# Two transformer blocks on one core: remainder and rounded products of block 1's up projection, grouped by kind within a chunk

**Profile.** One profiled execution on the slowest core, in us unless ns is written; L12 is line 12 of the kernel. 1 busy time (PEld: TensorE's weight loads), 2 busy tenths in 40 slices (PEclk: granted clock), 3 DMA queues, 4 the chain that ended last, 5 costly groups with the idle time before them and its releaser, 6 DMA issues.

```text
span 2631.4 us, 35881 instructions
## 1 busy us (share of the span) xinstructions
PE 2604.3 (99%) x12534; PEld 2147.8 (82%) x12534; DVE 1505.6 (57%) x1844; ACT 1300.5 (49%) x1692; POOL 81.1 (3%) x90
## 2 busy tenths in 40 slices
PE   8999999999999999999999999999999999999998
PEld 6777788888888888888887777888888888888886
DVE  5556556777777754455756555456545454544454
ACT  5444445555555543345644465444554445454443
POOL 1000000110111100000000000000000000000000
PEclk9999999999999999999999999999999999999999
DMA  7645555666666565665665544655566666666554
GB/s 219 215 144 151 160 179 172 196 185 188 185 184 187 186 197 192 193 199 189 180 175 152 154 145 147 195 192 184 183 187 190 190 186 190 191 186 207 194 195 145
DMA packets 301397, 479.50 MB, mean 182 GB/s; under 512 B 15314, under 2 KB 123972, under 8 KB 301040
## 3 DMA queue, kind: packets, MB, share of 16 engines
q1 hardware_dynamic: 299680, 471.93, 58.3%
q0 software_dynamic: 1616, 6.20, 0.7%
HBM read 475.96 MB, written 2.10 MB: 182 GB/s over the span
## 4 chain that ended last, share of the span: by engine, by line
PE 97%; DVE 1%; ACT 1%; DMA 0%; issue 0%; ACTq 0%; SPq 0%; DVEq 0%
PE acc L564 24%; PE acc L566 24%; PE acc L565 24%; PE acc L851 12%; PE acc L849 6%; DVE WL L1487 1%; PE tp L592 1%; ACT WH L1072 1%; PE acc L848 1%; PE tp L661 1%; PE tp L653 1%; PE tp L643 1%; PE tp L695 0%; PE tp L1034 0%; PE tp L974 0%; PE tp L958 0%
## 5 line engine op out<-in xcount | busy, mean ns | idle before, releaser
L1487 DVE TENSOR_TENSOR WL<-WR,WH 128x1024 fp32r<-128x1024 f32 x892 | 1103.4, 1238 | 1011.1 <-ACT WH L1072 1007.0
L1072 ACT ACTIVATE WH<-WR 128x1024 fp32r<-128x1024 f32 x892 | 944.9, 1060 | 1232.6 <-PE acc L566 1043.1
L564 PE MATMUL acc<-WH,A 128*128 128x512 f32 x1328 | 525.4, 396 | 2.3 <-DVE vec L1559 1.7
L566 PE MATMUL acc<-WH,A 128*128 128x512 f32 x1328 | 518.0, 390 | 0.0
L565 PE MATMUL acc<-WL,A 128*128 128x512 f32 x1328 | 517.7, 390 | 0.0
L851 PE MATMUL acc<-A,WH 128*128 128x512 f32 x1320 | 467.7, 398 | 0.0
L849 PE MATMUL acc<-A,WL 128*128 128x256 f32 x1408 | 388.2, 281 | 0.0
L564 PEld LDWEIGHTS acc<-WH,A 128*128 128x128 f32 x1328 | 249.7, 188 | 60.8 <-issue 8.8
L851 PEld LDWEIGHTS acc<-A,WH 128*128 128x128 f32 x1320 | 248.0, 188 | 59.2
L566 PEld LDWEIGHTS acc<-WH,A 128*128 128x128 f32 x1328 | 249.5, 188 | 53.1
L565 PEld LDWEIGHTS acc<-WL,A 128*128 128x128 f32 x1328 | 249.9, 188 | 50.0 <-issue 0.2
(11 more groups left out here) (279 smaller groups left out, 1979.4 us busy)
## 6 DMA issues: line engine op xcount, KB each, us to landing
WR<-in_w_in_dram SPq DMA_DIRECT2D x200, 512.0 KB, 3.7
WR<-in_w_ffn_up_dram SPq DMA_DIRECT2D x176, 512.0 KB, 3.6
WR<-in_w_ffn_down_dram SPq DMA_DIRECT2D x176, 512.0 KB, 4.3
WR<-in_w_ffn_in_dram SPq DMA_DIRECT2D x176, 512.0 KB, 4.1
WR<-in_w_out_dram SPq DMA_DIRECT2D x64, 512.0 KB, 3.6
WR<-in_w_in_dram SPq DMA_DIRECT2D x64, 256.0 KB, 3.0
WR<-in_w_ple_gate_dram SPq DMA_DIRECT2D x32, 512.0 KB, 3.7
WR<-in_w_branch_a_dram SPq DMA_DIRECT2D x16, 512.0 KB, 3.6
```

Source lines behind the costliest of these rows:

```text
L564: pe.matmul(o, H[:, kt + k, cols], WH[:, s, k], start=begin, stop=False)
L566: mm = pe.matmul(o, L[:, kt + k, cols], WH[:, s, k], start=False, stop=end)
L1072: act.activation(WH[:, n % RING], WR[:, n % RING], ACT.Copy).then_inc(hi_done, 1)
L1487: dve.tensor_tensor(WL[:, n % RING], WR[:, n % RING], WH[:, n % RING].bitcast(F32), ALU.subtract).then_inc(lo_done, 1)
```

**Starting point.**

- time, median of 3 runs: 2634.28 us (2634.01 to 2634.48)
- profiled execution, own time: 2633.08 us
- span of the profiled execution: 2631.4 us
- TensorE products (PE): 2604.3 us busy, 99% of the span, 12534 instructions
- TensorE weight loads (PEld): 2147.8 us busy, 82%
- VectorE (DVE): 1505.6 us, 57%
- ScalarE (ACT): 1300.5 us, 49%
- chain that ended last, by engine: PE 97%, DVE 1%, ACT 1%
- granted TensorE clock, mean: 0.999
- products of the changed lines: L848 x88, L849 x1408, L851 x1320
- first and last start on L849: 428.9 us, 925.8 us

**Computes.**

```python
D_MODEL, SEQ, D_FF = 2048, 256, 5632
...
h = rms_norm(x, norm_ffn_w[i])
u = causal_depthwise_conv(h @ w_ffn_up[i], w_ffn_conv[i], b_ffn_conv[i])   # w_ffn_up: 2048 x 11264
u_gate, u_val = jnp.split(u, 2, axis=-1)
x = x + (jax.nn.gelu(u_gate) * u_val) @ w_ffn_down[i]
```

**Patch.** Within a chunk the two kinds of product no longer alternate. In the first chunk of a tile (`q == 0`) the eight products with the rounded weights come first, since they open the accumulation, and then the eight with the remainder; in the other three chunks the eight with the remainder come first and then the eight with the rounded weights. The products themselves, the waits and the signal at the chunk's end are as before.

```diff
                     high = WH[:, n % RING].rearrange("p a (b n) -> p (a b) n", n=T)
                     low = WL[:, n % RING].rearrange("p a (b n) -> p (a b) n", n=T)
-                    for k in range(4):
-                        kt = 4 * q + k
-                        for f in range(2):
-                            o, cols = acc[:, a, f, :], slice(f * P, (f + 1) * P)
-                            if kt == 0:
-                                pe.matmul(o, high[:, k, cols], both(kt), start=True, stop=False)
-                            pe.matmul(o[:, 0:T], low[:, k, cols], AH[:, kt], start=False, stop=False)
-                            if kt:
-                                mm = pe.matmul(o, high[:, k, cols], both(kt), start=False, stop=(kt == KT - 1))
+                    places = [(k, f) for k in range(4) for f in range(2)]
+
+                    def remainders():
+                        for k, f in places:
+                            mm = pe.matmul(acc[:, a, f, 0:T], low[:, k, f * P:(f + 1) * P], AH[:, 4 * q + k], start=False,
+                                           stop=False)
+                        return mm
+
+                    def rounded():
+                        for k, f in places:
+                            kt = 4 * q + k
+                            mm = pe.matmul(acc[:, a, f, :], high[:, k, f * P:(f + 1) * P], both(kt), start=(kt == 0),
+                                           stop=(kt == KT - 1))
+                        return mm
+
+                    if q == 0:
+                        rounded()
+                        mm = remainders()
+                    else:
+                        remainders()
+                        mm = rounded()
                     mm.then_inc(chunk_used, 1)
```

**Estimate beforehand.** The prediction took TensorE to bound the stretch. Grouping was to save 1232 x 0.0059 = 7.3 us, of which two thirds were taken: 5 us, giving 2629.3 us, range 2622 to 2637 us.

**After the run.** About level: a run takes 0.19% less time than it did.

| | before | after |
|---|---|---|
| time, median of 13 runs each | 2633.67 us (2632.45 to 2634.80) | 2628.77 us (2628.00 to 2629.29) |
| ratio of the runs, 95% interval | | 0.9981 (0.9974 to 0.9988) |
| profiled execution, own time | 2633.08 us | 2628.77 us |
| span of the profiled execution | 2631.4 us | 2627.1 us |
| PE busy | 2604.3 us | 2599.9 us |

The kernel became 4.9 us faster. The changed stage holds all of it: from its first product to its last it took 497.3 us before and takes 491.9 us now, 5.4 us less. It happened to begin 1.0 us later in the profiled execution, which leaves the 4.3 us by which the spans differ.

The account below looks back on a forecast made before the run.

Parts of the forecast that it names:

- TensorE alone bounds the stage: Block 1's up projection: TensorE is busy for all of the 180 us read; VectorE, ScalarE and DMA queues only follow its pace.
- a long product costs more when it alternates with short ones than beside its like: Up projection: a 512-column product takes 0.24 us before the next short one, against 0.2264 us among its like in the down projection.
- The price of a short product in a run: Two adjacent remainder products of 256 columns, behind the two rounded ones opening a tile, take 0.24 us, 0.12 us each.
- The way to the other side: Eight short products in a row each wait 0.19 us for a load: 86 us more, 2720 us; slower by over 0.2%: 0.13.
- the full sum: Gain over all pairs of the changed stage taken apart: 1232 x 0.0059 = 7.3 us.
- seven in eight of 1408 pairs: The 1232 pairs of a remainder and a rounded product said to gain 0.0059 us each.
- the size of one term: A long product in a run at 0.2264 us, from the down projection; with 0.12 us a pair takes 0.3464 us.
- The cut to two thirds: The 7.3 us gain lowered to 5 us, in doubt that long products fall to 0.2264 us here, since the operands differ.

**Why the prediction was right, and where a step of it was not.**

The prediction was that the kernel gets 5 us faster, from 2634.3 to 2629.3 us; it measured 2628.77 us, 4.9 us below the 2633.67 us of before in 13 runs each, a ratio of 0.9981 (0.9974 to 0.9988). The range of 2622 to 2637 us held the time of before too, so it alone did not tell a gain from none. The cause is on TensorE, and it is the order of lengths: a 256-column and a 512-column product in strict turn take 0.3527 us together, and grouped by kind they take 0.3485 us. Over the 1408 pairs, of which the first hundred or so gained nothing, this shortens the stage by 5.4 us in the profiled executions.

**That TensorE alone bounds the stage** held. TensorE is busy without a gap before and after, the granted clock stays 1.00, and the stage's own length fell by 5.4 us, from 497.3 to 491.9 us, while the down projection behind it kept its pace.

**That a long product costs more when it alternates with short ones than beside its like** was read from the trace and held. Three other explanations were tested and fell. With the products in turn but each in the other PSUM bank than the one before it the kernel gained nothing (2633.95 us against 2633.37 us). With the short product over 384 columns, which leaves a weight load over 0.17 us where loads in a row start 0.13 us apart, the order in turn cost 10.1 us against grouped (2719.19 and 2709.13 us), not less than with 256. With the remainder product over 512 columns, so that kinds and weight tiles alternate but lengths do not, every product took 0.227 us and the excess was gone.

**The price of a short product in a run**, 0.12 us from two neighbours in one place of the trace, held: 1.91 us for sixteen. The way to the other side, short products that outrun their weight loads and wait 0.19 us each, did not come about.

**The step that failed** is the full sum, 7.3 us, from seven in eight of 1408 pairs that gain 0.0059 us each; it was 2.4 us more than the 4.9 us measured. Its first fault is the size of one term: a long product in a run was put at the 0.2264 us of the down projection. The first five behind a run of short ones take 228 to 236 ns, which brings the mean of a run of eight to 0.230 us, and a grouped pair to 0.3485 us instead of 0.3464 us. Its second fault is the count, which takes each meeting of the two kinds to cost the same, so that the gain grows with the meetings that are taken away. With groups of two, which leave half of the meetings, the kernel measured 2628.31 us against 2633.37 us, the whole gain. The cut to two thirds was made for a doubt about that very term, but the reason given, that the operands differ, was not it: with all products over 512 columns, on the operands of this stage, each took 0.227 us. That two thirds came out so near was luck.

**What stays open** is what happens inside TensorE. Within a chunk the starts repeat to about a nanosecond: in turn, short and long take 113 and 233, 118 and 241, 120 and 236 ns, and then again from the first; the kernel in turn with the other banks shows the same six numbers. In one kernel, with 512 and 256 columns alternating inside the runs of remainder products, one run of three per tile had no excess (0.3465 us a pair, the sum of the two in settled runs of their own, against 0.351 and 0.350 us in the others), while the eight long ones ahead of it took 0.233 us each instead of 0.227 us. So the excess belongs to a pattern into which the sequence of lengths settles, and what came before has a say in it; no rule for an arbitrary sequence comes out of these runs. The records show starts and modelled ends, not which stage of the engine holds the product back; that was not tried further.

The Trainium skill, page "TensorE: Matmul & The Clock Gate", section "Back-to-back issue gap", gives N / 2.4 + 2.5 ns for the distance of isolated products at the full clock, and says that in a stream the loads and the products set it together, with 131 ns for a product of 512 columns. By that formula, an estimate, 256, 384 and 512 columns would take 109, 163 and 216 ns. The runs of equal length here settled at 120, 173 and 227 ns at a granted clock of 1.00, about 11 ns more than the formula each, and 512 columns are far above 131 ns; the measurement decides.

**What to carry to other kernels.**

Where one engine is busy without a gap, look at the distance from start to start and not at the duration of an instruction: the sum of what two kinds cost in runs of their own, held against what they cost in turn, shows an excess that no idle column lists. Where long and short products alternate one by one, try two and two before any larger regrouping; here that took the whole gain. Do not price such an excess per meeting before a second group size has been measured.

**What the runs showed of the hardware that was not expected.**

- Two lengths of product in strict turn cost more than in groups, and in the two cases here no less when the lengths are nearer: the kernels in turn were 4.9 us slower than grouped with 256 and 512 columns, 10.1 us slower with 384 and 512, and where both are 512 there was no excess (0.227 us each).
- Groups of two are as good as groups of eight (a pair takes 0.3488 and 0.3485 us, from whole tiles).
- The excess of a change of length can stay in a run of equal lengths: eight 512-column products took 0.227 us each in the down projection, 0.230 us behind a run of 256-column ones, 0.231 us behind a run of 384-column ones and 0.233 us behind a run in which 512 and 256 take turns.
- The PSUM bank of the product before made no measurable difference: in turn with other banks, the kernel had 1023 starts in the 180 us in which the kernel before had 1022.
